# Two gate projections of four columns each, joined into one product of 36 stationary columns

**Trace summary.** How to read it: one execution, slowest core, us unless ns; L and a number is a source line. 1 busy time by engine, 2 the same in 40 slices (tenths; PEclk the granted TensorE clock), 3 DMA queues, 4 the chain that set the end, 5 groups by cost and what they waited for, 6 DMA issues and landing times.

```text
span 773.0 us, 16254 instructions
## 1 busy us (share of the span) xinstructions
PE 731.4 (95%) x7101; PEld 619.4 (80%) x7101; DVE 389.7 (50%) x823; ACT 259.5 (34%) x471; POOL 55.3 (7%) x90
## 2 busy tenths in 40 slices
PE   5699999999999999899999999899999999998895
PEld 3598979788887787789999998786877777886683
DVE  3639832356564553587444754444433343545524
ACT  4544543323322132533253435211111111213625
POOL 4000030002203003010000011000000000000000
PEclk9999999999999999999999999997999999999998
DMA  9452434237538256354895532999999999999102
GB/s 265 146 162 78 136 93 137 63 93 254 178 109 277 64 164 231 96 204 157 304 389 179 164 109 102 394 397 373 373 418 419 417 421 418 418 418 413 67 1 69
DMA packets 72172, 177.19 MB, mean 229 GB/s; under 512 B 6355, under 2 KB 51763, under 8 KB 59812
## 3 DMA queue, kind: packets, MB, share of 16 engines
q1 hardware_dynamic: 66516, 155.99, 54.9%
q0 software_dynamic: 5584, 20.15, 7.6%
HBM read 165.15 MB, written 10.97 MB: 228 GB/s over the span
## 4 chain that ended last, share of the span: by engine, by line
PE 83%; DMA 5%; DVE 5%; ACT 5%; issue 1%; SPq 0%; DVEq 0%; ACTq 0%
PE bank L616 11%; PE bank L618 10%; PE bank L617 10%; PE bank L920 7%; PE bank L944 7%; PE bank L910 6%; PE bank L935 4%; DMA egu<-in_w_up_dram 3%; ACT w_hi L1128 2%; PE bank L709 2%; PE bank L780 2%; DVE w_lo L1607 2%; PE bank L1063 2%; PE bank L1064 2%; PE bank L1067 1%; PE bank L964 1%
## 5 line engine op out<-in xcount | busy, mean ns | idle before, releaser
L1607 DVE TENSOR_TENSOR w_lo<-wring,w_hi 128x1024 fp32r<-128x1024 f32 x84 | 103.7, 1237 | 122.4 <-ACT w_hi L1128 121.9
L1128 ACT ACTIVATE w_hi<-wring 128x1024 fp32r<-128x1024 f32 x84 | 88.4, 1056 | 192.5 <-PE bank L618 192.5
L616 PE MATMUL bank<-h_hi,w_hi 128*128 128x320 f32 x448 | 144.2, 322 | 6.9 <-DVE h_lo L1595 5.0
L617 PE MATMUL bank<-h_lo,w_hi 128*128 128x320 f32 x448 | 139.3, 311 | 0.0
L618 PE MATMUL bank<-h_hi,w_lo 128*128 128x320 f32 x448 | 139.0, 310 | 0.0
L616 PEld LDWEIGHTS bank<-h_hi,w_hi 128*128 128x128 f32 x448 | 85.0, 190 | 18.3 <-issue 15.9
L617 PEld LDWEIGHTS bank<-h_lo,w_hi 128*128 128x128 f32 x448 | 85.3, 190 | 0.3 <-issue 0.2
L618 PEld LDWEIGHTS bank<-h_hi,w_lo 128*128 128x128 f32 x448 | 85.1, 190 | 0.0
L920 PE MATMUL bank<-egu,xb 128*32 128x128 f32 x2048 | 67.3, 283 | 3.3 <-DMA egu<-in_w_up_dram 2.3
L920 PEld LDWEIGHTS bank<-egu,xb 128*32 128x32 f32 x2048 | 61.1, 112 | 10.3 <-DMA egu<-in_w_up_dram 3.8
L944 PE MATMUL bank<-sel,yb 32*128 32x320 f32 (+4 forms) x768 | 64.4, 378 | 0.6 <-ACT yb L1341 0.5
(11 more groups left out here) (393 smaller groups left out, 1176.7 us busy)
## 6 DMA issues: line engine op xcount, KB each, us to landing
wring<-in_w_in_dram SPq DMA_DIRECT2D x32, 1024.0 KB, 5.6
egu<-in_w_gate_dram SPq DMA_DIRECT2D x32, 1024.0 KB, 10.9
egu<-in_w_up_dram SPq DMA_DIRECT2D x32, 1024.0 KB, 13.1
ed<-in_w_down_dram SPq DMA_DIRECT2D x32, 1024.0 KB, 10.8
cbuf<-in_state_mlstm_C_dram POOLq DMA_DIRECT2D x8, 1024.0 KB, 7.9
out_dram<-cbuf POOLq DMA_DIRECT2D x8, 1024.0 KB, 5.0
wring<-in_w_sout_dram SPq DMA_DIRECT2D x4, 1024.0 KB, 5.1
wring<-in_w_a_dram SPq DMA_DIRECT2D x4, 1024.0 KB, 5.9
```

Of the source, the lines that this page charges most:

```text
L616: pe.matmul(bk[:, 0:T], w[:, k, 0, :], hi[:, k, 0:T], start=(k == 0), stop=False)
L617: pe.matmul(bk[:, 0:T], w[:, k, 0, :], lo[:, k, 0:T], start=False, stop=False)
L1128: last = act.activation(hi[:, :, c, :], w[:, :, c * P:c * P + P], ACT.Copy)
L1607: last = dve.tensor_tensor(lo[:, :, a], w[:, :, a], hi[:, :, c, :].bitcast(F32), ALU.subtract)
```

**Old kernel.**

| | before |
|---|---|
| median of 3 runs | 771.25 us (770.74 to 776.82) |
| profiled execution, its own time | 775.55 us |
| profiled execution, span | 773.0 us |
| PE busy | 731.4 us (95%) |
| DVE busy | 389.7 us (50%) |
| ACT busy | 259.5 us (34%) |
| granted TensorE clock, mean | 0.981 of full speed |

**Task.**

```python
h = rms_norm(x, g_mix)
xm, v, o_pre, i_pre, f_pre, s_b, s_c, s_x, gate_a, gate_b = split(h @ w_in)   # i_pre, f_pre: 4 columns each
...
xq = silu(causal_depthwise_conv(xm, mconv_buf, w_mconv))
q, k = xq @ w_q, xq @ w_k                         # per head
log_i = i_pre + b_i                               # (tokens, 4 heads)
log_f = log_sigmoid(f_pre + b_f)
hm, c1, n1, m1 = mlstm_chunkwise(q, k, v, log_i, log_f, c0, n0, m0)
```

**Change tried.** The weights of the two gates are laid out as one stationary operand of 36 columns: columns 0 to 31 hold i's four columns repeated eight times, columns 32 to 35 hold f's four. One product of 8 times three matmuls fills one bank; i is read from partitions 0 to 3, f from partitions 32 to 35. The sections of fills lose one entry, so all later fills move by one bank in the rotation. The high and low halves of the gate weights are written by two instructions each in place of one, and the low half moves to the place of a buffer that is used later (`ssT`).

```diff
-        wif_lo = at("wif_lo", [P, KD, 2 * H], plan["wif"][0], F32R)
...
-        wif_hi = at("wif_hi", [P, KD, 2 * H], plan["wv_hi"][1], F32R)
+        wif_hi = at("wif_hi", [P, KD, 32 + H], plan["wv_hi"][1], F32R)
+        wif_lo = at("wif_lo", [P, KD, 32 + H], plan["ssT"][0], F32R)
+        assert plan["wif_hi"][1] <= plan["s1"][1]
+        i_wide = lambda a: a[:, :, 0:32].rearrange("p k (r h) -> p k r h", h=H)
+        i_eight = wif[:, :, 0:H].unsqueeze(2).to_broadcast([P, KD, 32 // H, H])
...
-        section("if", "dve", 2)
+        section("if", "dve", 1)
...
-            for g in range(2):
-                def mms(bk):
-                    c = slice(g * H, g * H + H)
-                    for k in range(KD):
-                        pe.matmul(bk[0:H, 0:T], wif_hi[:, k, c], h_hi[:, k, 0:T], start=(k == 0), stop=False)
-                        pe.matmul(bk[0:H, 0:T], wif_hi[:, k, c], h_lo[:, k, 0:T], start=False, stop=False)
-                        last = pe.matmul(bk[0:H, 0:T], wif_lo[:, k, c], h_hi[:, k, 0:T], start=False, stop=(k == KD - 1))
-                    return last
-                fill(("if", g), mms)
+            def mms(bk):
+                for k in range(KD):
+                    pe.matmul(bk[0:32 + H, 0:T], wif_hi[:, k, :], h_hi[:, k, 0:T], start=(k == 0), stop=False)
+                    pe.matmul(bk[0:32 + H, 0:T], wif_hi[:, k, :], h_lo[:, k, 0:T], start=False, stop=False)
+                    last = pe.matmul(bk[0:32 + H, 0:T], wif_lo[:, k, :], h_hi[:, k, 0:T], start=False, stop=(k == KD - 1))
+                return last
+            fill(("if", 0), mms)
...
-            act.activation(wif_hi[:, :, :], wif[:, :, :], ACT.Copy).then_inc(wif_split, 1)
+            act.activation(i_wide(wif_hi), i_eight, ACT.Copy)
+            act.activation(wif_hi[:, :, 32:32 + H], wif[:, :, H:2 * H], ACT.Copy).then_inc(wif_split, 1)
...
-            dve.tensor_tensor(wif_lo[:, :, :], wif[:, :, :], wif_hi[:, :, :].bitcast(F32), ALU.subtract).then_inc(wif_split, 1)
+            dve.tensor_tensor(i_wide(wif_lo), i_eight, i_wide(wif_hi).bitcast(F32), ALU.subtract)
+            dve.tensor_tensor(wif_lo[:, :, 32:32 + H], wif[:, :, H:2 * H], wif_hi[:, :, 32:32 + H].bitcast(F32), ALU.subtract).then_inc(wif_split, 1)
...
-            dve.tensor_scalar(R(0), acc(("if", 0))[0:H, 0:T], bif[:, 0:1], None, ALU.add).then_inc(empty, 1)
+            dve.tensor_scalar(R(0), acc(("if", 0))[0:H, 0:T], bif[:, 0:1], None, ALU.add)
+            dve.tensor_scalar(R(1), acc(("if", 0))[32:32 + H, 0:T], bif[:, 1:2], None, ALU.add).then_inc(empty, 1)
             lower(("v", 1))
-            filled(dve, ("if", 1))
-            dve.tensor_scalar(R(1), acc(("if", 1))[0:H, 0:T], bif[:, 1:2], None, ALU.add).then_inc(empty, 1)
```

More of the change, by code:

```diff
@@ L1665, in _ @@
             filled(dve, ("if", 0))
-            dve.tensor_scalar(R(0), acc(("if", 0))[0:H, 0:T], bif[:, 0:1], None, ALU.add).then_inc(empty, 1)
+            dve.tensor_scalar(R(0), acc(("if", 0))[0:H, 0:T], bif[:, 0:1], None, ALU.add)
+            dve.tensor_scalar(R(1), acc(("if", 0))[32:32 + H, 0:T], bif[:, 1:2], None, ALU.add).then_inc(empty, 1)
             lower(("v", 1))
-            filled(dve, ("if", 1))
-            dve.tensor_scalar(R(1), acc(("if", 1))[0:H, 0:T], bif[:, 1:2], None, ALU.add).then_inc(empty, 1)
             filled(dve, ("bb", 0))
             dve.tensor_copy(brow_all[:, :], acc(("bb", 0))[:, 0:G + E]).then_inc(empty, 1)
-            moved(dve, ("if", 1))
+            moved(dve, ("if", 0))
             dve.scalar_tensor_tensor(R(2), R(1), -1.0, R(1), ALU.mult, ALU.max).then_inc(gate_step, 1)
```

**Forecast.** Where the change acts, TensorE was taken to bound the kernel, VectorE close behind. Of 3.5 us of TensorE work removed, 0.65 + 0.93 = 1.6 us were to reach the end: 769.7 us, between 767.0 and 772.5.

**Outcome.** Change in run time: +0.55%.

The changed kernel takes 777.3 us (median of 16 runs, 774.35 to 782.28); the kernel before, run beside it, 773.03 us (16 runs, 770.2 to 777.11). The ratio is 1.0055, with a 95% interval of 1.0036 to 1.0075: slower by about 4.3 us, where 1.6 us less were forecast.

What follows compares the result with a forecast made beforehand.

Steps and rivals of the forecast that it cites:

- The gates: Gate products on TensorE: one product of 36 stationary columns takes 3.5 us like one of four, so 3.5 us of work go.
- Most of it turning into a wait for VectorE: At v's third weight quarter TensorE, starting 3.5 us earlier, waits for VectorE until about 82.05 us; 2.9 us become a wait.
- The 0.65 us: The part of the 3.5 us gain still left at v's third weight quarter after TensorE's wait for VectorE.
- The wait for ScalarE going as well, 1.6 us in sum: At v's fourth quarter the 0.93 us wait for ScalarE's copy of vn goes; with 0.65 us that sums to 1.6 us.
- The 1.6 us should last: After this stage TensorE is nearly always busy and its progress starts weight loads, so the 1.6 us gain reaches the end.
- The way to the other side: Experts' weight transfers, near 418 GB/s, set the end and swallow the gain; wider splits add early time: 771.8 us; no separate chance.
- The 0.5 us for the wider splits: Wider splits of the gate weights, early beside xm, add some 0.5 us in the slower case; the main forecast counted nothing.

**Why the prediction was wrong.**

**The main cause.** The change takes 48 instructions out of TensorE's stream, and 640 us later TensorE jumps over the code of a loop that isn't entered. After the change the branch instruction there took 3.71 us in place of 0.59, and TensorE stood idle for 4.09 us ahead of the last stage, while one 16 KB packet of the instruction queue came in; before, it was idle for 0.97 us, with no packet in it. With 59 instructions put back ahead of the jump, where TensorE waits for its input, the changed kernel fell from a ratio of 1.0055 to 0.9988, so the whole measured loss is gone with the gap. The kernel before, without any of the change but with 207 instructions more, which bring its jump to within one instruction of the changed kernel's place in a packet, rose to 1.005 with a gap of 3.72 us. That the target of the jump was what the packet brought is argued from its time: in all four profiles with the gap it begins 1.00 to 1.04 us after the branch, and the branch ends 1.35 to 1.43 us after it.

Of the 3.5 to 5.2 us that the place of the jump is worth in times, the idle time itself is about 3.1 us (4.09 less 0.97). Some of the rest may be the clock behind it. In the ten microseconds after the gap the granted clock was 0.76, which is 2.4 us of full clock, and 0.70 to 0.85 in the other three profiles with a gap; without one it was 1.00 twice, but 0.83 in the kernel before, so this part is not separated.

The Trainium skill has this in "Runtime: NRT & Kernel Launch", section "Instruction fetch mechanics": instructions are fetched ahead in order, in blocks of 16 KiB or 256 instructions, and a taken branch whose target lies outside the fetched blocks stalls until that block has come by DMA. The traces agree: packets of 16.3 KB, one of them within every gap, none where the gap is absent. In these runs a shift of the jump by 48 instructions, a fifth of such a block, decides between the two.

**The gates: right.** The forecast that one product with 36 columns takes as long as one with four held: 308 ns a matmul at either width, the weight load of 112 ns hidden, 3.5 us of TensorE work gone.

**Most of it turning into a wait for VectorE: right.** The forecast was that 2.9 of the 3.5 us turn into a wait at v's third quarter; 3.09 us were measured. The 0.65 us that were to be left there came out smaller: counted from the first product of xm, the quarter began 0.23 us earlier than before, and 0.48 us earlier in the two profiles of the changed kernel with 47 and 59 instructions put back.

**The wait for ScalarE going as well, 1.6 us in sum: a step that failed, by a term left out.** That wait of 0.93 us did vanish. But the new wait had a price that the sum put at nothing: the granted clock behind it was 0.51 for 3.4 us, 1.7 us lost, which is the whole forecast gain. From the first product of xm to the first of q and k TensorE took 75.3 us before and 75.1 to 75.5 us in the three profiles of the changed kernel that have the wait. With the wait filled by products that nobody reads the clock stayed at 1.00 and the stretch took 73.8 us in both profiles: the forecast gain, within 0.1 us. In whole times the filling is worth 1.4 us where the jump was in order (0.9988 to 0.997), with overlapping intervals: the traces show the mechanism, the times only point the same way.

**"The 1.6 us should last": the step that failed most.** The prediction followed the gain through engines, waits and transfers and took the rest of the program as unchanged, because no line of it was. The place of the rest in the instruction stream had changed: the 4.09 us at the jump, 3.1 us more than before, turned a change that had gained nothing in its own stage into a loss of 4.3 us.

**The way to the other side** named the experts' weight transfers. They did not decide: TensorE left the experts at 723.87 us, against 725.10 before, and the loss came after that. The 0.5 us for the wider splits did not come either: from the first product of xm to the first gate product TensorE took 32.15 us before and after. The gap at the jump was not among the rivals.

**What to carry to other kernels.**

In a long unrolled kernel that still holds a jump, the number of instructions ahead of the jump is a hidden parameter: when an edit changes it and the time moves by a few microseconds, look for idle time that nothing explains behind the jump with an instruction packet in it, and shift the stream by some instructions in idle time before judging the edit. Work taken from an engine that then waits for another one is not gained, and on TensorE such a wait can cost more than its length: here 3 us of wait brought 1.7 us of lost clock with it.

**What the runs showed of the hardware that was not expected.**

A jump over unentered code costs TensorE little or about 3 us more, by its place alone: its branch instruction took 0.38 to 0.59 us in three profiles and 3.33 to 3.71 us in four, and the idle time at the jump was 0.96 to 0.97 us or 3.72 to 4.09 us, with nothing in between. One instruction can stand between the two, by the profiles: the changed kernel with 47 instructions added ahead of the jump had a gap of 3.77 us, the one with 48 had 0.96 us, and so had, with 0.97 us, the kernel before, whose jump stands at the same count.

A pause of 2.8 to 3.1 us on TensorE in a stage where it had been busy throughout came with 3.4 us at half clock in all three profiles that have it, beginning between 0.4 us before the end of the pause and 1.5 us after it; in the four profiles without it, two of them with the pause filled, the clock stayed whole there.
